# Second mixer: sample attention one slot forward, and output chunks loaded behind keys

## The chip, the cores and the metric

The kernel runs on one core of a Trainium2 chip. The metric is the device time of one execution in microseconds (us). TensorE (PE) multiplies, VectorE (DVE), ScalarE (ACT) and GpSimd (POOL) do the rest, and SyncE (SP) issues nearly all loads. Each engine works through its own instructions in the order in which they are written and waits at semaphores.

## What is computed

Two layers of a hybrid decoder for 256 prompt tokens and 64 sample tokens (8 sequences of 8): a mixer and a mixture of 16 experts in each layer, then a last norm. The change is in the second layer's mixer. Cut to what matters:

```
def odd_mixer(h, conv_prev, h0, pos, k_past, v_past, w_in, w_out, ...):
    proj = h @ w_in
    gy, xb, q, k, v = jnp.split(proj, ...)
    hc, conv_last, h_last = rglru(xb, conv_prev, h0, pos, ...)   # convolution, gates, scan
    yc = jax.nn.gelu(gy) * hc
    o = dilated_attn_prompt(q, k, v, rel_bias)                    # prompt, 8 heads
    o = dilated_attn_sample(q, concat([k_past, k]), concat([v_past, v]), rel_bias)   # sample
    y = jnp.concatenate([yc, o], axis=-1) @ w_out
```

The sample group reads 1024 old keys and values of each sequence from a cache in HBM; 256 of the 512 far ones and all 512 near ones are in use.

## The kernel before

**Tiles and chunks.** All products with weights are taken as three products of rounded parts. A chunk of 1 MB of weights is loaded by SP (`load_chunk`, L331), rounded by ACT (`split_hi`, L340, `w_hi`), and its rest is made by DVE (`split_lo`, L347, `w_lo`). The second mixer's input projection has 10 chunks, 20 tiles of 128 columns, two to a chunk: tiles 0 to 3 are queries, 4 to 7 keys, 8 to 11 values, 12 to 15 the convolution's input, 16 to 19 the gate branch. A tile is 24 matmuls (L355 to L357). Weight buffers are two, raw buffers three: a raw load waits until `w_lo` of the chunk three before is made, and `split_hi` until PE is through the tiles of the chunk two before. The output projection has 4 chunks (`AT_OUT1`) in the same buffers.

**Sample attention.** Sequences go in four pairs, 0 to 3. For each there are `sample_scores` (PE: far keys, near keys, own keys, L2738 and L2743), `sample_max` (DVE: three sums with the bias, L2462 to L2464, then a maximum), `sample_exp` (ACT, L2314), `sample_turn` (PE transposes, L2755), `sample_turned` (ACT copies, L2321), `sample_values` (PE, L2767 and L2772), `sample_masked` (DVE, L2476), `sample_out` (PE, L2778), `sample_kept` (DVE, L2482).

**Cache loads.** `KV_UNITS` is the order of 32 loads in 8 groups of four (two far of 0.5 MB, two near of 1 MB): keys 0, keys 1, values 0, keys 2, values 1, keys 3, values 2, values 3. The ring has four places, two far and two near, so that a group's loads go into places that the group before it has to leave (`kv_used`); SP issues them in its one order among the chunks (`load_kv`, L2253).

**Slots.** From tile 12 on each tile is followed by a slot: prompt scores of one head (L2701, L2702), the turn of the head before (L2711), values of the one before that (L2722 to L2724), and one or two steps of the sample. The same slots are written out on DVE (maximum, convolution of one row of channels in slots 12 to 15, norm, splits) and ACT (exponents, copies, gates). The gates (L2686) are two sets of four, in slots 16 and 17. Behind tile 19 stands a last stretch: the lru's scan on DVE, the gate product, and the splits `y_hi` and `y_lo`, on which the output projection waits (L2868). The counts `MIX1_TENSOR`, `MIX1_SCALAR` and `MIX1_VECTOR` give each step its place in its engine's semaphore and follow the written order.

**POOL.** It adds the masks to the biases once, stores values and keys as soon as tile 11 is evicted (L2983, L2984), and later the convolution's and lru's states. `conv(0)` on DVE writes over the values and waits for their store.

Of the kernel before, what the change touches and what calls it, by code (L numbers as in the profile page):

```python
# [27 lines left out]
HT = 4  # L28
# [49 lines left out]
def counted(*names):  # L78
# [6 lines left out]
MIX1_TENSOR = counted("v1_turned0", "v1_turned1", "v1_turned2", "p_scores0", "s_scores0",  # L85
                      "p_scores1", "p_turned0", "s_scores1",
                      "s_turned00", "s_turned01", "s_turned02", "p_scores2", "p_turned1", "p_out0", "s_values0",
                      "s_out0", "p_scores3", "p_turned2", "p_out1", "s_scores2",
                      "s_turned10", "s_turned11", "s_turned12", "p_scores4", "p_turned3", "p_out2", "gate0", "gate1", "gate2", "gate3", "s_values1",
                      "s_out1", "p_scores5", "p_turned4", "p_out3", "s_scores3", "gate4", "gate5", "gate6", "gate7",  # L90
                      "s_turned20", "s_turned21", "s_turned22", "p_scores6", "p_turned5", "p_out4", "s_values2",
                      "s_out2", "p_scores7", "p_turned6", "p_out5",
                      "s_turned30", "s_turned31", "s_turned32", "p_turned7", "p_out6", "s_values3", "p_out7", "s_out3")
MIX1_SCALAR = counted("lam_exp", "lam_ln", "v1_tok0", "v1_tok1", "v1_tok2", "p_exp0",
                      "s_exp0", "p_exp1", "p_tok0",
                      "s_tok00", "s_tok01", "s_tok02", "p_exp2", "p_tok1",
                      "s_exp1", "p_exp3", "p_tok2",
                      "s_tok10", "s_tok11", "s_tok12", "p_exp4", "p_tok3",
                      "s_exp2", "p_exp5", "p_tok4", "lru_tanh", "lru_exp",
                      "s_tok20", "s_tok21", "s_tok22", "p_exp6", "p_tok5", "lru_root",  # L100
                      "s_exp3", "p_exp7", "p_tok6", "gelu", "s_tok30", "s_tok31", "s_tok32", "p_tok7")
# [55 lines left out]
def decoder_layers(nc, ins, outs, stop=None):  # L157
    with ExitStack() as ctx:
# [2107 lines left out]
        def mix1_act(eng):  # L2266
# [56 lines left out]

            for t in range(V_DONE):
                chunk_after(t)
            eng.wait_ge(S("biases_made"), 1)
            vector_did(eng, "pads_zeroed")

            chunk_after(12)
# [57 lines left out]
        def mix1_dve(eng):  # L2387
# [787 lines left out]
```

## Time and profile before

| | us |
|---|---|
| median of 3 runs | 1141.65 (1141.34 to 1144.91) |
| the profiled execution | 1145.79 |
| its span, first to last instruction | 1144.0 |
| PE busy | 1076.3 (94%) |
| DVE busy | 804.7 (70%) |
| ACT busy | 640.1 (56%) |
| TensorE's granted clock, mean | 0.961 |

Times of the trace are us from the span's start. A line in order of time gives start, length, engine, line of the code, operation, output and input, count, and in brackets the idle time just before and what ended it. "issue" is time in which the engine waited for nothing that the profile shows. The slots of the second mixer lie at 662 to 776.

### The profile page before, as it was taken

How to read it: one execution, taken by the hardware profiler on the slowest of the kernel's cores; microseconds unless marked ns; L12 is line 12 of the kernel's file. 1: busy time of each engine (PE TensorE's matmuls, PEld its weight loads, DVE VectorE, ACT ScalarE, POOL GpSimd, SP SyncE). 2: the span in 40 equal slices, each digit the busy share in tenths (PEclk: the TensorE clock that was granted, in tenths of full speed). 3: DMA queues.
4: the chain of work that ended last, by engine and by line, in shares of the span. 5: the costliest groups of instructions: out<-in, count | busy, mean ns of one | idle time of the engine just before them, and what ended most of it. 6: DMA issues, size and time to landing. Idle time of an engine off the chain costs nothing.

```text
span 1144.0 us, 17555 instructions
## 1 busy us (share of the span) xinstructions
PE 1076.3 (94%) x7410; PEld 899.2 (79%) x7410; DVE 804.7 (70%) x901; ACT 640.1 (56%) x652; POOL 16.2 (1%) x23
## 2 busy tenths in 40 slices
PE   8999999999999999999967988889999999999996
PEld 8999889877688888888856956568768888888884
DVE  5358545475778989989852676374578898988983
ACT  4556223433666777777742332464367777777672
POOL 0000000000000000000003000000000000000000
PEclk9989999699999999999987989989999999999998
DMA  9332100225479999999926478562458999999961
GB/s 345 122 112 81 39 3 3 75 100 200 185 287 355 351 351 351 361 358 350 359 90 249 148 272 313 204 254 97 162 216 312 353 350 346 361 360 357 357 241 48
DMA packets 40324, 271.07 MB, mean 237 GB/s; under 512 B 5056, under 2 KB 5520, under 8 KB 9520
## 3 DMA queue, kind: packets, MB, share of 16 engines
q1 hardware_dynamic: 39616, 267.11, 63.2%
q0 software_dynamic: 624, 2.76, 0.6%
q8 instruction: 63, 1.03, 0.4%
q14 instruction: 21, 0.17, 0.0%
HBM read 265.78 MB, written 4.07 MB: 236 GB/s over the span
## 4 chain that ended last, share of the span: by engine, by line
PE 84%; DVE 6%; ACT 3%; DMA 3%; issue 3%; SPq 0%; DVEq 0%; ACTq 0%
PE ps L908 10%; PE ps L909 10%; PE ps L910 10%; PE ps L934 5%; PE ps L936 5%; PE ps L935 5%; PE ps L355 4%; PE ps L356 4%; PE ps L357 4%; PE ps L1716 3%; DMA arena<-in_k_near 3%; PE ps L946 1%; PE ps L921 1%; PE ps L947 1%; ACT w_hi L340 1%
## 5 line engine op out<-in xcount | busy, mean ns | idle before, releaser
L347 DVE TENSOR_TENSOR w_lo<-raw,w_hi 128x2048 fp32r<-128x2048 f32 x76 | 174.0, 2289 | 46.8 <-ACT w_hi L340 46.8
L340 ACT ACTIVATE w_hi<-raw 128x2048 fp32r<-128x2048 f32 x76 | 145.4, 1914 | 93.8 <-PE ps L357 38.0
L347 DVE TENSOR_TENSOR lo_more<-raw_more,hi_more 128x2048 fp32r<-128x2048 f32 x48 | 109.9, 2289 | 20.6 <-ACT hi_more L340 20.6
L347 DVE TENSOR_TENSOR w_lo<-raw_more,w_hi 128x2048 fp32r<-128x2048 f32 x48 | 109.9, 2290 | 15.6 <-ACT w_hi L340 15.5
L347 DVE TENSOR_TENSOR lo_more<-raw,hi_more 128x2048 fp32r<-128x2048 f32 x48 | 109.9, 2290 | 15.3 <-ACT hi_more L340 15.3
L340 ACT ACTIVATE hi_more<-raw 128x2048 fp32r<-128x2048 f32 x48 | 91.9, 1915 | 27.6 <-PE ps L910 27.6
L355 PE MATMUL ps<-h_hi,w_hi 128*128 128x320 f32 x320 | 103.2, 323 | 0.0
L340 ACT ACTIVATE w_hi<-raw_more 128x2048 fp32r<-128x2048 f32 x48 | 92.0, 1917 | 16.8 <-PE ps L936 16.8
L356 PE MATMUL ps<-h_lo,w_hi 128*128 128x320 f32 x320 | 101.0, 316 | 0.0
L357 PE MATMUL ps<-h_hi,w_lo 128*128 128x320 f32 x320 | 100.6, 314 | 0.0
L340 ACT ACTIVATE hi_more<-raw_more 128x2048 fp32r<-128x2048 f32 x48 | 91.9, 1914 | 11.4 <-PE ps L936 10.0
L908 PE MATMUL ps<-hi_more,h_hi 128*128 128x512 f32 x170 | 69.1, 406 | 0.0
L909 PE MATMUL ps<-lo_more,h_hi 128*128 128x512 f32 x170 | 67.6, 398 | 0.0
L910 PE MATMUL ps<-hi_more,h_lo 128*128 128x512 f32 x170 | 67.0, 394 | 0.0
L355 PEld LDWEIGHTS ps<-h_hi,w_hi 128*128 128x128 f32 x320 | 62.1, 194 | 2.7 <-issue 2.1
L356 PEld LDWEIGHTS ps<-h_lo,w_hi 128*128 128x128 f32 x320 | 62.1, 194 | 0.2
L357 PEld LDWEIGHTS ps<-h_hi,w_lo 128*128 128x128 f32 x320 | 62.1, 194 | 0.0
L908 PE MATMUL ps<-w_hi,h_hi 128*128 128x512 f32 x150 | 60.8, 405 | 0.0
L909 PE MATMUL ps<-w_lo,h_hi 128*128 128x512 f32 x150 | 59.6, 398 | 0.0
L910 PE MATMUL ps<-w_hi,h_lo 128*128 128x512 f32 x150 | 58.9, 392 | 0.0
L934 PE MATMUL ps<-w_hi,hid_hi 128*128 128x512 f32 x144 | 57.3, 398 | 1.4 <-DVE hid_lo L1094 1.4
L936 PE MATMUL ps<-w_hi,hid_lo 128*128 128x512 f32 x144 | 57.0, 396 | 0.0
(502 smaller groups left out, 2335.4 us busy)
## 6 DMA issues: line engine op xcount, KB each, us to landing
raw<-in_stream SPq DMA_DIRECT2D x125, 1024.0 KB, 7.0
raw_more<-in_stream SPq DMA_DIRECT2D x96, 1024.0 KB, 7.1
arena<-in_k_near SPq DMA_DIRECT2D x8, 1024.0 KB, 9.5
arena<-in_v_near SPq DMA_DIRECT2D x8, 1024.0 KB, 7.5
arena<-in_k_far SPq DMA_DIRECT2D x8, 512.0 KB, 5.2
arena<-in_v_far SPq DMA_DIRECT2D x8, 512.0 KB, 5.0
arena<-in_bias_prompt SPq DMA_DIRECT2D x1, 1536.0 KB, 7.7
xt<-in_x SPq DMA_DIRECT2D x2, 640.0 KB, 4.8
```

Source lines behind the costliest of these rows:

```text
L340: eng.activation(hi_slot(W_SLOT[c]), raw_chunk(c), ACT.Copy).then_inc(S("w_hi_made"), 1)
L347: eng.tensor_tensor(lo_slot(W_SLOT[c]), raw_chunk(c), hi_slot(W_SLOT[c]), ALU.subtract).then_inc(S("w_lo_made"), 1)
L355: eng.matmul(ps[:, bank, 0:T], hi[:, m, k, :], x_hi[:, k, :], start=(k == 0), stop=False)
L356: eng.matmul(ps[:, bank, 0:T], hi[:, m, k, :], x_lo[:, k, :], start=False, stop=False)
L357: mm = eng.matmul(ps[:, bank, 0:T], lo[:, m, k, :], x_hi[:, k, :], start=False, stop=(k == KT - 1))
L908: eng.matmul(out, xh, hi[:, k, :], start=(n == 0 and k == 0), stop=False)
L909: eng.matmul(out, xh, lo[:, k, :], start=False, stop=False)
L910: mm = eng.matmul(out, xl, hi[:, k, :], start=False, stop=(n == 1 and k == 3))
L934: eng.matmul(out, ht_hi[:, k, :], hi[:, k, :], start=(e % 4 == 0 and k == 0), stop=False)
L935: eng.matmul(out, ht_hi[:, k, :], lo[:, k, :], start=False, stop=False)
L936: mm = eng.matmul(out, ht_lo[:, k, :], hi[:, k, :], start=False, stop=(e % 4 == 3 and k == HT - 1))
L1716: mm = eng.matmul(at_head(bank, s, o), lhs[o:o + 64, s, :], rhs[o:o + 64, s, :], start=True, stop=True)
```

## The change

PE takes the sample scores of pair 0 behind tile 9 instead of behind tile 12, with an added wait for the evictions of the key tiles; DVE and ACT take their maximum and exponent there. Each other sample step moves forward by about one slot on PE, DVE and ACT: scores 1 to 3 from slots 13, 15 and 17 to 12, 14 and 16, values 0 to 3 from slots 14, 16, 18 and the end to 13, 15, 17 and 19, and the turns ahead of them. Output projections `sample_out` 0 to 2 keep their distance of one tile to the values. On SP the loads of output chunks 2, 0 and 1 move behind the cache groups 1, 2 and 4 (counted from 0), where before they stood ahead of group 1, behind group 2 and behind group 3. No instruction but the wait is added; none is taken out.

```diff
--- before.py
+++ after.py
@@ -82,31 +82,31 @@
...
-MIX1_TENSOR = counted("v1_turned0", "v1_turned1", "v1_turned2", "p_scores0", "s_scores0",
...
+MIX1_TENSOR = counted("s_scores0", "v1_turned0", "v1_turned1", "v1_turned2", "p_scores0", "s_scores1",
...
@@ -2323,6 +2323,7 @@
 
             for t in range(V_DONE):
                 chunk_after(t)
+            sample_exp(0)
             eng.wait_ge(S("biases_made"), 1)
             vector_did(eng, "pads_zeroed")
 
@@ -2330,30 +2331,31 @@
             v1_rows()
             prompt_exp(0)
 
+            sample_turned(0)
             chunk_after(13)
-            sample_exp(0)
+            sample_exp(1)
             prompt_exp(1)
             prompt_turned(0)
 
-            sample_turned(0)
             chunk_after(14)
             prompt_exp(2)
             prompt_turned(1)
 
+            sample_turned(1)
             chunk_after(15)
-            sample_exp(1)
+            sample_exp(2)
             prompt_exp(3)
             prompt_turned(2)
 
-            sample_turned(1)
             chunk_after(16)
             prompt_exp(4)
             prompt_turned(3)
             for j in range(HT):
                 gate_out(j)
 
+            sample_turned(2)
             chunk_after(17)
-            sample_exp(2)
+            sample_exp(3)
             prompt_exp(5)
             prompt_turned(4)
             for j in range(HT):
@@ -2362,20 +2364,18 @@
             eng.activation(lru_m, lru_a, ACT.Tanh, scale=-1.0).then_inc(S("mix1_scalar"), 1)
             eng.activation(lru_a, lru_a, ACT.Exp).then_inc(S("mix1_scalar"), 1)
 
-            sample_turned(2)
             chunk_after(18)
             prompt_exp(6)
             prompt_turned(5)
             vector_did(eng, "lru_square")
             eng.activation(lru_m, lru_m, ACT.Sqrt).then_inc(S("mix1_scalar"), 1)
 
+            sample_turned(3)
             chunk_after(19)
-            sample_exp(3)
             prompt_exp(7)
             prompt_turned(6)
             eng.wait_ge(S("in1_taken"), IN1_TILES)
             eng.activation(gy, gy, ACT.Gelu_apprx_tanh).then_inc(S("mix1_scalar"), 1)
-            sample_turned(3)
             prompt_turned(7)
             vector_did(eng, "yc_made")
             eng.activation(h_hi[:, 0:4, :], gy, ACT.Copy).then_inc(S("y_hi"), 1)
@@ -2574,6 +2574,8 @@
                 tile_out(t)
                 if t % 2:
                     split_lo(eng, AT_IN1 + t // 2 + 2)
+                if t == 9:
+                    sample_max(0)
 
             tile_out(12)
             prompt_max(0)
@@ -2581,7 +2583,7 @@
             eng.wait_ge(S("value_stored"), 16)
             conv(0)
             prompt_norm(0)
-            sample_max(0)
+            sample_max(1)
 
             tile_out(13)
             prompt_max(1)
@@ -2589,16 +2591,16 @@
             conv(1)
             prompt_norm(1)
             sample_queries(2)
-            sample_max(1)
+            sample_masked(0)
 
             tile_out(14)
+            sample_kept(0)
             prompt_max(2)
             conv(2)
             prompt_norm(2)
-            sample_masked(0)
+            sample_max(2)
 
             tile_out(15)
-            sample_kept(0)
             prompt_max(3)
             split_lo(eng, AT_IN1 + 9)
             conv(3)
@@ -2606,39 +2608,38 @@
             prompt_norm(3)
             prompt_kept(0)
             sample_queries(3)
-            sample_max(2)
+            sample_masked(1)
 
             tile_out(16)
+            sample_kept(1)
             prompt_max(4)
             prompt_norm(4)
-            sample_masked(1)
+            sample_max(3)
             lru_log()
 
             tile_out(17)
-            sample_kept(1)
             prompt_max(5)
             split_lo(eng, AT_OUT1)
             prompt_norm(5)
             prompt_kept(1)
-            sample_max(3)
+            sample_masked(2)
 
             tile_out(18)
+            sample_kept(2)
             lru_in()
             prompt_max(6)
             prompt_norm(6)
             lru_square()
-            sample_masked(2)
 
             tile_out(19)
-            sample_kept(2)
             prompt_max(7)
             split_lo(eng, AT_OUT1 + 1)
             prompt_norm(7)
             prompt_kept(2)
+            sample_masked(3)
             lru_scan()
             scalar_did(eng, "gelu")
             eng.tensor_tensor(gy, gy, lru_t, ALU.mult).then_inc(S("mix1_vector"), 1)
-            sample_masked(3)
             prompt_kept(3)
             sample_kept(3)
             vector_did(eng, "yc_made")
@@ -2738,6 +2739,8 @@
                             mm = eng.matmul(ps[32 * s:32 * s + 32, NEAR_BANK if half else FAR_BANK, 0:NEAR if half else FAR], qx[:, r, bb, 2 * jp + jj, :],
                                             keys[bb][:, 2 * jp + jj, :], start=(jj == 0), stop=(jj == 1))
                     mm.then_inc(S("kv_used"), 2)
+                if p == 0:
+                    eng.wait_ge(S("in1_taken"), 2 * HT)
                 for jj in range(2):
                     for s, bb, jp in STRIPS:
                         mm = eng.matmul(ps[32 * s:32 * s + 32, FAR_BANK, FAR:FAR + TS], qx[:, r, bb, 2 * jp + jj, :], k1[:, 2 * jp + jj, TP:T],
@@ -2786,64 +2789,65 @@
             norm_pe(eng, 2)
             for t in range(2, V_DONE):
                 in1_tile(t)
+                if t == 9:
+                    sample_scores(0)
 
             in1_tile(12)
             v1_turn()
             prompt_scores(0)
-            sample_scores(0)
-
+            sample_scores(1)
+
+            sample_turn(0)
             in1_tile(13)
             prompt_scores(1)
             prompt_turn(0)
-            sample_scores(1)
-
-            sample_turn(0)
+            sample_values(0)
+
             in1_tile(14)
+            sample_out(0)
             prompt_scores(2)
             prompt_turn(1)
             prompt_values(0)
-            sample_values(0)
-
+            sample_scores(2)
+
+            sample_turn(1)
             in1_tile(15)
-            sample_out(0)
             prompt_scores(3)
             prompt_turn(2)
             prompt_values(1)
-            sample_scores(2)
-
-            sample_turn(1)
+            sample_values(1)
+
             in1_tile(16)
+            sample_out(1)
             prompt_scores(4)
             prompt_turn(3)
             prompt_values(2)
             gates(0)
-            sample_values(1)
-
+            sample_scores(3)
+
+            sample_turn(2)
             in1_tile(17)
-            sample_out(1)
             prompt_scores(5)
             prompt_turn(4)
             prompt_values(3)
-            sample_scores(3)
+            sample_values(2)
             gates(1)
 
-            sample_turn(2)
             in1_tile(18)
+            sample_out(2)
             prompt_scores(6)
             prompt_turn(5)
             prompt_values(4)
-            sample_values(2)
-
+
+            sample_turn(3)
             in1_tile(19)
-            sample_out(2)
             prompt_scores(7)
             prompt_turn(6)
             prompt_values(5)
-
-            sample_turn(3)
+            sample_values(3)
+
             prompt_turn(7)
             prompt_values(6)
-            sample_values(3)
             prompt_values(7)
             sample_out(3)
 
@@ -2913,15 +2917,11 @@
                 eng.dma_start(to, ins[name]).then_inc(S("bias_loaded"), 16)
             for c in range(AT_IN1 + RAW_RING, AT_OUT1):
                 load_chunk(eng, c)
-            load_chunk(eng, AT_OUT1 + 2)
-            for n in range(KV_RING, 3 * KV_RING):
+            for n in range(KV_RING, len(KV_UNITS)):
                 load_kv(eng, n)
-            load_chunk(eng, AT_OUT1)
-            for n in range(3 * KV_RING, 4 * KV_RING):
-                load_kv(eng, n)
-            load_chunk(eng, AT_OUT1 + 1)
-            for n in range(4 * KV_RING, len(KV_UNITS)):
-                load_kv(eng, n)
+                for k, chunk in ((2, AT_OUT1 + 2), (3, AT_OUT1), (5, AT_OUT1 + 1)):
+                    if n + 1 == KV_RING * k:
+                        load_chunk(eng, chunk)
             for c in range(AT_OUT1 + RAW_RING, AT_MOE1 + RAW_RING):
                 load_chunk(eng, c)
             eng.wait_ge(S("out1_taken"), 1)
```

## Rows read from the trace of the kernel before

**Rows 1.** Busy time by long stretches: us, then each engine, TensorE's clock, DMA share, GB/s.
```profile
665.60:776.40 110.80, 91.12 (x778) 64.49 (x776) 69.40 (x177) 49.70 (x90) 1.08 (x2) 0.89 0.68 255
...
835.00:1118.00 283.00, 280.75 (x1273) 229.16 (x1273) 245.67 (x155) 201.41 (x140) 0.00 (x0) 1.00 0.89 329
```

**Rows 2.** Waits of PE, 600 to 800: waiting line, releaser: total, times, longest.
```profile
PE ps L2738 <- DMA arena<-in_k_near: 8.0, 3, 3.9
PE ps L2755 <- issue: 2.9, 1, 2.9
PE ps L2686 <- ACT arena L2290: 2.2, 1, 2.2
```

**Rows 3.** PE in order of time, slots 12 and 13: start, us, instruction, idle before.
```profile
667.90 2.79 PE L2738 MATMUL ps<-arena,hid 128*32 128x256 f32 x32
...
675.88 1.07 PE L2738 MATMUL ps<-arena,hid 128*32 128x256 f32 x16
680.83 3.64 PE L2738 MATMUL ps<-arena,hid 128*32 128x512 f32 x16 [3.87 <-DMA arena<-in_k_near]
...
686.25 1.73 PE L2755 MATMUL ps<-consts,arena 128*128 128x128 f32 x7 [1.36 <-DVE arena L2464]
```

**Rows 4.** ACT in order of time: two chunk splits, each behind its odd tile.
```profile
655.34 1.92 ACT L340 ACTIVATE w_hi<-raw 128x2048 fp32r<-128x2048 f32 x1 [5.12 <-PE ps L357]
662.38 1.92 ACT L340 ACTIVATE w_hi<-raw 128x2048 fp32r<-128x2048 f32 x1 [5.12 <-PE ps L357]
```

**Rows 5.** DVE in order of time: two splits, a masked product, a bias sum.
```profile
657.29 2.29 DVE L347 TENSOR_TENSOR w_lo<-raw,w_hi 128x2048 fp32r<-128x2048 f32 x1 [1.52 <-ACT w_hi L340]
...
698.34 0.48 DVE L2476 SCALAR_TENSOR_TENSOR arena<-ps,state,consts 128x256 f32<-128x256 f32 x1
...
704.46 2.28 DVE L347 TENSOR_TENSOR w_lo<-raw,w_hi 128x2048 fp32r<-128x2048 f32 x1
...
712.21 0.21 DVE L2464 TENSOR_TENSOR arena<-ps,arena 128x64 f32<-128x64 f32 x1
```

**Rows 6.** PE in order of time, slots 14 to 16.
```profile
694.51 2.80 PE L2767 MATMUL ps<-arena,h 128*32 128x256 f32 x48
...
704.31 1.07 PE L2738 MATMUL ps<-arena,hid 128*32 128x256 f32 x16
707.52 1.92 PE L2738 MATMUL ps<-arena,hid 128*32 128x512 f32 x16 [2.14 <-DMA arena<-in_k_near]
...
712.53 0.96 PE L2755 MATMUL ps<-consts,arena 128*128 128x128 f32 x7 [2.86 <-issue]
```

**Rows 7.** SP's queue in order of time; a line's length runs to its last issue.
```profile
659.61 7.37 SPq L331 DMA_DIRECT2D raw<-in_stream  x2
...
685.37 0.43 SPq L331 DMA_DIRECT2D raw<-in_stream  x1
...
697.37 0.80 SPq L2253 DMA_DIRECT2D arena<-in_k_near  x2
```

**Rows 8.** POOL in order of time: the store of the values.
```profile
663.11 0.57 POOL L2983 DMA_DIRECT2D out_value<-arena  x1 [37.69 <-DVE arena L2416]
```

**Rows 9.** DMA issues, 580 to 800: count, KB, median us to landing.
```profile
out_conv<-state POOLq DMA_DIRECT2D x1, 54.0 KB, 5.2
...
out_lru<-state POOLq DMA_DIRECT2D x1, 18.0 KB, 1.7
```

**Rows 10.** Busy time by short stretches, columns as in rows 1.
```profile
662.00:680.00 18.00, 14.95 (x137) 11.44 (x136) 14.83 (x34) 9.88 (x17) 1.10 (x2) 0.99 0.95 359
...
680.00:682.00 2.00, 1.17 (x8) 0.45 (x12) 1.89 (x7) 0.00 (x0) 0.00 (x0) 0.50 0.89 348
...
710.00:718.00 8.00, 5.47 (x29) 5.50 (x30) 3.57 (x11) 1.02 (x3) 0.54 (x1) 0.79 1.01 420
```

**Rows 11.** The chain that ended last, 640 to 780: start, us, what.
```profile
748.94 0.42 PE ps L2701 x2
...
774.69 1.76 issue
```

More of the change, by code:

```diff
@@ L84 @@
                       "gated_biased", "wkv_operands", "bonus_made", "yb_made", "gn_centred", "gn_turned", "gn_scaled", "ya_first", "ya_made")
-MIX1_TENSOR = counted("v1_turned0", "v1_turned1", "v1_turned2", "p_scores0", "s_scores0",
[L86 to L101, printed above, removed]
@@ L102 @@
[L102 to L109 removed]
+MIX1_TENSOR = counted("s_scores0", "v1_turned0", "v1_turned1", "v1_turned2", "p_scores0", "s_scores1",
+                      "s_turned00", "s_turned01", "s_turned02", "p_scores1", "p_turned0", "s_values0",
+                      "s_out0", "p_scores2", "p_turned1", "p_out0", "s_scores2",
+                      "s_turned10", "s_turned11", "s_turned12", "p_scores3", "p_turned2", "p_out1", "s_values1",
+                      "s_out1", "p_scores4", "p_turned3", "p_out2", "gate0", "gate1", "gate2", "gate3", "s_scores3",
+                      "s_turned20", "s_turned21", "s_turned22", "p_scores5", "p_turned4", "p_out3", "s_values2", "gate4", "gate5", "gate6", "gate7",
+                      "s_out2", "p_scores6", "p_turned5", "p_out4",
+                      "s_turned30", "s_turned31", "s_turned32", "p_scores7", "p_turned6", "p_out5", "s_values3",
+                      "p_turned7", "p_out6", "p_out7", "s_out3")
@@ new lines @@
+MIX1_SCALAR = counted("lam_exp", "lam_ln", "s_exp0", "v1_tok0", "v1_tok1", "v1_tok2", "p_exp0",
+                      "s_tok00", "s_tok01", "s_tok02", "s_exp1", "p_exp1", "p_tok0",
+                      "p_exp2", "p_tok1",
+                      "s_tok10", "s_tok11", "s_tok12", "s_exp2", "p_exp3", "p_tok2",
+                      "p_exp4", "p_tok3",
+                      "s_tok20", "s_tok21", "s_tok22", "s_exp3", "p_exp5", "p_tok4", "lru_tanh", "lru_exp",
+                      "p_exp6", "p_tok5", "lru_root",
+                      "s_tok30", "s_tok31", "s_tok32", "p_exp7", "p_tok6", "gelu", "p_tok7")
@@ new lines @@
+MIX1_VECTOR = counted("lam_abs", "lam_u", "pads_zeroed", "qx0", "qx1", "xe_lead", "s_biased0", "s_max0", "p_max0", "p_normed0", "s_biased1", "s_max1",
+                      "p_max1", "p_normed1", "qx2", "s_masked0",
+                      "attn_out0", "p_max2", "p_normed2", "s_biased2", "s_max2",
+                      "p_max3", "xc_made", "p_normed3", "p_kept0", "qx3", "s_masked1",
+                      "attn_out1", "p_max4", "p_normed4", "s_biased3", "s_max3", "log_a",
+                      "p_max5", "p_normed5", "p_kept1", "s_masked2",
+                      "attn_out2", "p_max6", "p_normed6", "lru_square",
+                      "p_max7", "p_normed7", "p_kept2", "s_masked3", "lru_kept", "yc_made", "p_kept3", "attn_out3")
```

8 lines of the change are left out of this document (removed).

## The prediction

> **What bounds the kernel now.** I read the stretches first. In the mixer's attention stretch, 665.6 to 776.4, TensorE (PE) is busy 91.1 of 110.8 us at a mean clock of 0.89; in the second expert layer it is busy 280.8 of 283 [rows 1]. So only the mixer has idle PE time to win, and what comes behind it is shifted whole: the span's end moves as the mixer's does. The waits of PE come next: near keys 8.0 us in three waits, the turn of sample scores 2.9, the gates 2.2 [rows 2]. PE's own lines put them in place: 3.87 us before the second sample scores and 1.36 before the turn behind them [rows 3], 2.14 and 2.86 around the third [rows 6].
>
> An idle stretch costs more than its length. From 680 to 682 the granted clock is 0.50, the lower level (1.2 GHz), after the idle 3.87 us, and the 16 near products take 3.64 us instead of 1.92 [rows 3, 6, 10]. After the idle 2.14 us there is no such loss [rows 6]. [...]
>
> **Part 1: first sample scores behind tile 9.** The ninth tile's end shows in ACT's split at 655.3; two tiles take 7.04 us, so one takes 3.52 [rows 4]. The scores cost 2.8 us for the cache products and about 0.1 to 0.4 more for the sample's own keys, 2.9 in all [rows 3]; tiles 10 to 12 run 2.9 later. Tile 12 ends at 655.1 + 2.9 + 3 x 3.52 = 668.6. The turned values and the first prompt scores take 2.3 (from tile 12's old end, 665.6, to the sample scores at 667.9 [rows 3]): 670.9. The second sample scores now stand here; their far part takes 1.07 [rows 3], so PE wants the near keys at 672.0.
>
> When do they land? SP issues them behind projection chunk 9, which went out at 659.6 [rows 7], when DVE had split chunk 6 (657.29 + 2.29 [rows 5]). That split waits for tile 9 and is not moved. So keys of pair 1 can't go out before 660.0 although their slots are free at 658. Flow started some 1.6 us after that issue; in 662 to 680, when requests followed one another, the core moved 359 GB/s [rows 10]. Chunk 9 and the group (two far halves of 0.52 MB, two near of 1.05) are 4.2 MB. Into this fall the stores of values and keys, 0.66 MB each, which POOL issues behind tile 11's eviction at 663.1 [rows 8], now 2.9 later. Before, they went ahead of these keys, which the first sample scores released at 670.8 [rows 3]; now they run beside them. The bounds: none of the stores goes ahead (4.2 / 0.36 = 11.7: 672.9 plus a tail of up to 1, so 673 to 674), or most of them do (1.1 MB more, 3 us later: 676 to 677). The row nearest to it is the 54 KB store of the convolution state: 5.2 us beside full loads, where a store of 18 KB without company took 1.7 [rows 9]. The two queues take turns, so I take 676.4.
>
> The Trainium skill (DMA: Bandwidth & Descriptors, section Queues, rings and completion order) says that each DMA engine goes round the queues that have work, a whole packet of some 9 to 17 descriptors at a time. By that rule the stores take their turn in full, which speaks for the later bound and against the change here; the row of the 5.2 us store agrees with taking turns.
>
> PE thus idles 4.4 us, the clock falls, and near and own products take 4.1 instead of 2.2: end at 680.5. Before, they ended at 684.9, but with tile 13, a prompt score and a prompt turn done, which from 670.8 to 675.9 took 5.0 [rows 3]. **Term 1: +0.5.** The hoisted scores gain nothing, because the key load was never waiting for them alone.
>
> **Part 2: value and key groups one slot forward, chunks behind keys.** DVE needs 1.2 us for the three bias sums ahead of the turn (the idle 1.36 [rows 3]), as before. Turn and tile 13 at the low clock, prompt score and turn: 689.1. Of the value group's bytes 9.7 MB have to move from 661.2 on (chunk 9, keys, stores, output chunk 2, values): 26.9 us, so 688.1. No wait. Sample values take 2.8 for 48 products and 56 are needed: 3.2 [rows 6]; end 692.3. Before, 697.7 with 5.6 us more work done (tile, prompt score, turn, values). **Term 2: -0.3, taken as 0.**
>
> Then the third scores. Output chunk 0 now stands ahead of their keys in SP's queue at a moment when it can't go: it waits until DVE has split projection chunk 8. In the old order it went out at 685.4 [rows 7], beside PE's tile 14, and flowed before the sample values freed their slots. DVE made the next such split 5 us behind its tile (704.46 + 2.28, tile 15 ended near 701.2 [rows 5, 6]); now tile 13 ends at 687.7, so the chunk goes at 692.4, just when the values free the key slots. Near keys landed 10.1 us after their issue at 697.4 (PE took them at 707.5 [rows 6, 7]); 1.05 MB ahead adds 1.05 / 0.36 = 2.9. PE has 6.6 us of work there (697.7 to 704.3) and 1.1 of far products [rows 6], and a new wait: the masked values for the output product come at DVE behind the convolution, 0.6 us after prompt norm; I make it 1.2 us late (a masked product took 0.48 [rows 5]). So the stall is 5.1 instead of 2.14 (+3.0), the wait +1.2, the lower clock in near products and next tile +2.0. **Term 3: +6.2.**
>
> From there on the new order is better. The scores' maxima no longer queue behind conv(3) and its copies at DVE, where their sums ended at 712.4 and held the turn 2.86 [rows 5, 6]; now 1.2: -1.7. The gates stand ahead of the fourth scores and, with their stall of 2.2 [rows 2], cover that group's load and output chunk 1: -1.9 of key wait (8.0 less 3.87 and 2.14 [rows 2, 3, 6]). The output product waits 1.3 for DVE again. Low clock in the tile behind, 1.6 before, is about the same or gone; the gates' half clock, 1.2, is likely gone. **Term 4: -4.0.**
>
> **Part 3: the tail.** From tile 18's end (748.9) to the first output projection (776.45) [rows 11] DVE and ACT form the chain: lru input, maximum, exponent, norm, square, root, split, last exponent, scan, gate product, two splits. PE has slack there, and before the change two of the sample's value products were in it. The third now stands ahead of tile 18, where PE is the chain: +3.2. The turn of scores 2 loses the second gates as cover of its bias sums: +1.2. **Term 5: +4.4.** In the tail itself the last masked values no longer wait for PE: about -0.6 once the added step for the third output is taken off. **Term 6: -0.6.** ACT turns sample scores 3 there in the time of their exponent: nothing. Taking the tail's work off PE frees nothing; if that cover were gone, it would be worth 3.2.
>
> **Sum.** 0.5 + 0 + 6.2 - 4.0 + 4.4 - 0.6 = +6.5. I take +6, as the half clock may end earlier than I let it. The profiled execution took 1145.8 (span 1144.0), 4 above the median 1141.65, and I carry the difference over: span 1150.0, median 1147.7.
>
> **Rivals.**
> *Same.* The stores stay out of the keys' way: keys at 673.5, an idle stretch of 1.5, no loss of clock, tile 13 done at 681.7, chunk 8 split at 686.2. Output chunk 0 then flows while PE multiplies values, and the third keys land near 702: a stall of 1. Term 1 is gone, the values at 688 (term 2) are the next wait, and term 3 keeps little. PE ends its products at 704.2. Tile 18 keeps its time if they end at 703.7 (709.7 before [rows 6], less the 5.6 of work not yet done, less terms 4 and 5, +0.4). So +0.5, with the tail's -0.6: -0.1, 1141.5. For it: all these loads have one queue. Against it: the 5.2 us store.
>
> *Faster.* The queue is never empty and runs at 420 GB/s, as in 710 to 718 [rows 10]. The values land at 685, and everything through the third keys (13.9 MB from 661.2) at 694 to 699; PE ends their products between 697.5 and 701, I take 699.5. Against 703.7 that is -4.2, with the tail's -0.6: -4.8, 1136.9. It decides if the third keys land before 701. Against it: the stretch of the first key group, stores among it, moved 359 GB/s [rows 10].
>
> *Slower still.* The low clock lasts as after the first wait, about 10 us, at both idle stretches, and holds whole tiles at twice their time: one more tile, +3.5 to +4, so 1152.
>
> The change does what it says in program order; that the keys are not really issued earlier than chunk 9 allows is part of the forecast.
>
> **How the numbers follow.** Forecast (+3.4 to +8) 0.42, same 0.28, faster 0.17, slower still 0.13. A measurement of this kernel tells about 0.3%, 3.4 us, from no change. The same case spreads from -3.4 to +3.4, and some of it and of the forecast's lower edge change places; faster by over 0.3% then is 0.19, within 0.32, slower 0.49. Range 1137 to 1152: it leaves out about half of the faster case and half of the slowest. The forecast's own range is 1144 to 1150.
>
> **What would show it.** PE's near products of the second scores at 675 to 677 with an idle 3 to 5 us (term 1; without it, the same case). Output chunk 0 issued within 1 us of the values' end and a key wait of 4 to 6 us at the third scores (term 3; an issue before 687 would refute it). No key wait at the fourth (term 4). From tile 18's end to the output projection 26 to 28 us as before (term 5; 23 would mean that PE was the bound in the tail). The prediction is wrong at its root if the third keys land before 701.

## The result, and the profile after

The changed kernel takes 1146.5 us (median of 20), the kernel before 1141.3 (20): ratio 1.0053, 95% interval 1.003 to 1.0075, or 3.4 to 8.6 us slower. The forecast was 1147.7, +6.

In the traces of this document the first tile behind the norm starts anywhere from 617.8 to 628.1 us, behind code that no experiment changes, so a span shows nothing here: the profiled execution of the changed kernel is the fastest of its 20, span 1138.5, and is shorter than that of before. Stages can be compared. The first line of each pair below is the mixer, from the first tile behind its norm to the first output projection; the second is output projection, norm and routing. Columns are as in rows 1: us, busy time of the five engines with counts, TensorE's clock, DMA share, GB/s. The kernel before:

```profile
626.67:776.45 149.78, 130.05 (x1042) 103.37 (x1041) 93.03 (x216) 64.60 (x101) 2.19 (x4) 0.92 0.62 227
776.45:834.94 58.49, 56.11 (x321) 45.92 (x322) 31.60 (x76) 25.53 (x42) 0.00 (x0) 1.00 0.33 127
```

The changed kernel, first trace:

```profile
617.90:769.04 151.14, 125.52 (x1043) 100.46 (x1041) 93.12 (x216) 64.26 (x101) 2.18 (x4) 0.95 0.60 225
769.04:829.44 60.40, 57.98 (x322) 47.80 (x322) 31.59 (x76) 25.53 (x42) 0.00 (x0) 0.97 0.32 123
```

The changed kernel, third trace:

```profile
617.77:775.36 157.59, 131.82 (x1042) 104.30 (x1041) 92.99 (x216) 64.52 (x101) 2.19 (x4) 0.90 0.58 216
775.36:835.93 60.57, 58.17 (x322) 47.98 (x322) 31.62 (x76) 25.56 (x42) 0.00 (x0) 0.96 0.32 122
```

With the traces taken later: the mixer took 149.8 and 149.7 before, and 151.1, 153.3 and 157.6 after (mean 154.0, +4.3); the stage behind it 58.5 and 58.5 before, 60.4, 60.9 and 60.6 after (+2.1). The sum, +6.4, lies inside the measured interval. Everything behind is the same, 309 us. So the change costs some 2 us at the output projection in each of the three traces, and 1 to 8 in the mixer, where the traces differ by the clock.

PE's waits of the changed kernel, grouped, answer rows 2 (first trace; us in all, count, longest; line numbers are a few higher than before: L2739 scores, L2758 turn, L2770 values, L2872 output projection):

```profile
PE ps L2739 <- DMA arena<-in_k_near: 6.9, 2, 3.6
PE ps L2872 <- issue: 5.1, 1, 5.1
```

Its timeline of PE answers rows 3 and 6 (start, us, in brackets the wait ahead and its releaser):

```profile
666.79 3.13 PE L2739 MATMUL ps<-arena,hid 128*32 128x512 f32 x16 [3.28 <-DMA arena<-in_k_near]
671.70 0.96 PE L2758 MATMUL ps<-consts,arena 128*128 128x128 f32 x7 [1.35 <-DVE arena L2464]
679.55 1.93 PE L2770 MATMUL ps<-arena,h 128*32 128x256 f32 x32 [1.04 <-DMA arena<-in_v_near]
693.16 1.92 PE L2739 MATMUL ps<-arena,hid 128*32 128x512 f32 x16 [3.60 <-DMA arena<-in_k_near]
696.62 0.95 PE L2758 MATMUL ps<-consts,arena 128*128 128x128 f32 x7 [1.31 <-issue]
```

The wait of the second pair's keys is nearly as long as before (3.28 against 3.87), that of the third is longer (3.60 against 2.14), that of the fourth is gone, and the one ahead of the output projection has grown from 1.76 (rows 11) to 5.1. Its view of the DMA issues (answering rows 8 and 9; KB, us from issue to landing) shows the two stores that run beside the second keys:

```profile
out_value<-arena POOLq DMA_DIRECT2D x1, 640.0 KB, 9.4
out_key<-arena POOLq DMA_DIRECT2D x1, 640.0 KB, 12.8
```

The kernel before, in the same view:

```profile
out_value<-arena POOLq DMA_DIRECT2D x1, 640.0 KB, 3.3
out_key<-arena POOLq DMA_DIRECT2D x1, 640.0 KB, 4.4
```

SP's queue in its timeline (answering rows 7) has the loads in order:

```profile
652.16 1.17 SPq L2253 DMA_DIRECT2D arena<-in_k_near  x2
...
680.70 0.33 SPq L331 DMA_DIRECT2D raw<-in_stream  x1
681.07 0.91 SPq L2253 DMA_DIRECT2D arena<-in_k_far  x2
682.02 1.20 SPq L2253 DMA_DIRECT2D arena<-in_k_near  x2
```

A store that took about 3 to 4 us before takes 9 to 13 beside the keys. Output chunk 0 goes out at 680.70, right ahead of the third keys.

DVE waits for the longer store too, since `conv(0)` writes over the values. Its timeline in the changed kernel:

```profile
666.92 0.64 DVE L2514 TENSOR_SCALAR arena<-arena,params 128x256 f32<-128x256 f32 x2 [2.96 <-DMA out_value<-arena]
```

From there DVE works without a gap to the last bias sum of the second scores, at 671.33, and PE's turn follows at 671.70.

### The profile page after: what moved, and what is told of

Same layout as the page of the kernel before. It is cut to its first block, busy times and chain, and to the rows that moved or that the text cites. A ratio compares the mean times of both kernels' runs of the same rounds, so it can differ in the third digit from the quotient of the medians.

```text
span 1138.5 us, 17555 instructions
## 1 busy us (share of the span) xinstructions
PE 1062.6 (93%) x7410; PEld 887.6 (78%) x7410; DVE 804.8 (71%) x901; ACT 639.6 (56%) x652; POOL 16.2 (1%) x23
## 4 chain that ended last, share of the span: by engine, by line
PE 81%; DVE 8%; ACT 4%; DMA 4%; issue 3%; SPq 0%; DVEq 0%; ACTq 0%
PE ps L908 11%; PE ps L909 10%; PE ps L910 10%; PE ps L934 5%; PE ps L936 5%; PE ps L935 5%; PE ps L355 3%; PE ps L356 3%; PE ps L357 3%; PE ps L1716 2%; DMA arena<-in_k_near 2%; DVE w_lo L347 1%; PE ps L946 1%; PE ps L921 1%; ACT w_hi L340 1%
## 5 line engine op out<-in xcount | busy, mean ns | idle before, releaser
L356 PEld LDWEIGHTS ps<-h_lo,w_hi 128*128 128x128 f32 x320 | 60.9, 190 | 0.2
L935 PE MATMUL ps<-w_lo,hid_hi 128*128 128x512 f32 x144 | 56.9, 395 | 0.0
```

The source lines that it names most:

```text
L356: eng.matmul(ps[:, bank, 0:T], hi[:, m, k, :], x_lo[:, k, :], start=False, stop=False)
L935: eng.matmul(out, ht_hi[:, k, :], lo[:, k, :], start=False, stop=False)
```

## The experiments

All ratios are to the kernel before on the same chip, with the 95% interval. "Mixer" is the stage above.

**1. The hoist alone.** The kernel before, with sample scores and maximum 0 behind tile 9 and chunk 2 behind key group 1.

```diff
                 in1_tile(t)
+                if t == 9:
+                    sample_scores(0)
...
             prompt_scores(0)
-            sample_scores(0)
...
-            load_chunk(eng, AT_OUT1 + 2)
-            for n in range(KV_RING, 3 * KV_RING):
+            for n in range(KV_RING, len(KV_UNITS)):
                 load_kv(eng, n)
+                for k, chunk in ((2, AT_OUT1 + 2), (3, AT_OUT1), (4, AT_OUT1 + 1)):
+                    if n + 1 == KV_RING * k:
+                        load_chunk(eng, chunk)
```

> The kernel before, with two parts of the change alone: sample scores and maximum of pair 0 behind tile 9, and output chunk 2 loaded behind key group 1. All other sample steps stay in their old slots. My theory: the hoist does release the key load some 7 us earlier; the change wins nothing with it because the second scores move forward by just as much. Left in slot 13 they find their keys there: the wait of 3.87 us and the half clock behind it go, keys 1 land near 667 to 668 after their tile's slot began, and the whole is 5 to 8 us faster than before (ratio 0.993 to 0.996). Rival: the load queue is the bound from the first group on (chunk 9, stores, values, chunk 0), so the wait only moves to the first values or the third scores: within 2 us of before (0.998 to 1.002).

Measured: 1.0023 (0.999 to 1.0055), mixer 152.9. The wait for the second pair's keys is gone, and two others stand in its place. The timeline of DVE in this kernel:

```profile
668.76 0.64 DVE L2514 TENSOR_SCALAR arena<-arena,params 128x256 f32<-128x256 f32 x2 [3.71 <-DMA out_value<-arena]
```

And that of PE:

```profile
672.39 0.90 PE L2712 MATMUL ps<-consts,hid 128*128 128x128 f32 x3 [4.21 <-DVE hid L2500]
681.40 0.96 PE L2758 MATMUL ps<-consts,arena 128*128 128x128 f32 x7 [4.09 <-DVE arena L2464]
```

conv(0) waits 3.71 us for the values' store, the prompt norm is queued behind it on DVE, PE's prompt turn waits 4.21 for that norm, and the turn of sample scores waits 4.09 for DVE, which reaches the second bias sums behind conv(1). The gain I expected is not there; the number is near the rival's, but not by its mechanism.

**2. Chunk 2 behind the keys, alone.** Only the last part of the diff above, on the kernel before.

> The kernel before with the load of output chunk 2 behind key group 1, nothing else. My theory: that chunk's 1 MB stood ahead of the second pair's keys and kept them 2 to 3 us; the wait of 3.87 us falls to about 1.5, the clock is not lowered, and the whole is 2 to 5 us faster (0.996 to 0.998). Rival: the keys are released by the sample scores only 4 us after that chunk went out, so it is mostly over by then and the order matters little: within 1 us of before.

Measured: 1.0002 (0.9967 to 1.0037), mixer 150.6, the key wait 3.96. The rival holds in its number. Its reason, that the chunk is mostly over when the keys are released, is argued and not measured.

**3. The old tail.** The changed kernel with `sample_values` 2 and 3, `sample_masked` 2 and 3 and `sample_out(2)` back in the old places.

```diff
             prompt_values(3)
-            sample_values(2)
             gates(1)
...
             prompt_values(4)
+            sample_values(2)
```

> The changed kernel, with the third and fourth sample values, their masking and outputs back in their old places (behind tile 18 and at the end). My theory (term 5): from tile 18's end on, DVE and ACT are the chain and PE has slack, so sample values 2 cost 3.2 us ahead of tile 18 and nothing behind it: tile 18 ends 3 us earlier than in the changed kernel, the tail stays at 26 to 28 us, and the whole is 2 to 4 us faster than the changed kernel (1.002 to 1.0035 of before). Rival: the place of these steps is indifferent, since the tail is PE's as well: the same as the changed kernel (1.005), with a tail 3 us longer.

Measured: 1.0118 (1.0083 to 1.0154), mixer 156.1. From tile 18's end to the output projection it takes 26.6 us, the changed kernel 27.0, the kernel before 27.5: the tail doesn't see whether PE has those products in it, as I had said. But the 3.2 us ahead of tile 18 don't come back either. ACT's timeline in this kernel:

```profile
741.53 1.91 ACT L340 ACTIVATE w_hi<-raw 128x2048 fp32r<-128x2048 f32 x1 [2.89 <-PE ps L357]
743.46 1.28 ACT L2314 ACT_TABLE_LOAD   x1
744.75 0.99 ACT L2314 ACTIVATE arena<-arena,state 128x832 f32<-128x832 f32 x1
...
747.10 1.28 ACT L2292 ACT_TABLE_LOAD   x1
748.40 0.95 ACT L2292 ACTIVATE attn_low<-ps,params 128x320 f32<-128x320 f32 x2
```

And PE's:

```profile
748.98 2.50 PE L2687 MATMUL ps<-arena 128*128 128x320 f32 x4 [4.14 <-ACT attn_low L2292]
```

The same line in the changed kernel:

```profile
736.78 1.34 PE L2687 MATMUL ps<-arena 128*128 128x320 f32 x4 [0.92 <-ACT attn_low L2292]
```

Without the values in front, the gates wait 4.14 us for ACT, which splits a chunk, loads two tables and takes two exponents in that slot, and the next products run at the low clock. A second chain lay right behind PE's: with the values or without, the gates go on 7.5 us behind tile 17's end (741.44 to 748.98 here, 729.23 to 736.78 in the changed kernel).

**4. Stores cut to a fortieth.** The changed kernel; most of the two outputs is left out.

```diff
-            eng.dma_start(outs["value"], v1)
+            eng.dma_start(outs["value"][:, 0:1, 0:32], v1[:, 0:1, 0:32])
```

The store of the keys is cut in the same way.

> The changed kernel with the stores of values and keys cut from 640 KB to 16 KB each (most of these two outputs is left out). My theory (term 1): the stores share the queue with the second pair's keys; without them the near keys land 10 to 11 us after their issue instead of 13.8, PE's idle stretch before them falls from 3.3 us to under 1, the clock is not lowered there, and the whole is 2 to 5 us faster than the changed kernel (1.001 to 1.0035 of before). Rival: reads and writes do not share, the keys are late because of projection chunk 9 alone: landing unchanged near 13.8 us, total as the changed kernel.

Measured: 1.0035 (1.0005 to 1.0064), mixer 148.1, 3 us under the shortest of the changed kernel. PE's timeline at the second scores:

```profile
671.81 1.92 PE L2739 MATMUL ps<-arena,hid 128*32 128x512 f32 x16 [1.15 <-DMA arena<-in_k_near]
```

The wait falls from about 3.2 to 1.15 and the products run at full clock. The traffic of the stores is shown to be 2 us of that wait. PE's turn behind these scores begins 50.8 us behind the first tile, 3.0 earlier than in the changed kernel, where DVE's wait of 2.96 us for the values' store stands ahead of it. In the total the two intervals overlap.

**5. The changed kernel again, three traces in all.**

> The changed kernel once more, for a second trace and more times. In its first trace the mixer (first tile behind the norm to the first output projection) takes 151.1 us against 149.8 before, and the output projection and routing behind it 60.4 against 58.5. Theory: these 3.3 us are the lasting part, and executions differ by clock drops in the attention slots: the second trace has the same waits (near keys of pairs 1 and 2 above 3 us, 5 us ahead of the output projection) and a mixer of 150 to 158. Rival: the first trace is typical and the rest of the difference comes from elsewhere in the span: mixer 150 to 152 again, total 1.003 to 1.0075 of before.

> The changed kernel, a third trace. Theory: same waits again, mixer 150 to 157, with low clock behind the third scores' wait in some executions. Rival: the mixer is 151 within half a microsecond and the second trace (153.3) was the exception.

Measured: 1.0079 (1.0045 to 1.0113); mixers 153.3 and 157.6, the second a little above its range. The waits are much the same, but that for the third keys was 2.42 us in the second trace, where I expected above 3; the clock is not the same. PE's timeline of the third trace, the third scores and the turn behind them, against 693.16 and 696.62 above:

```profile
695.82 3.64 PE L2739 MATMUL ps<-arena,hid 128*32 128x512 f32 x16 [3.84 <-DMA arena<-in_k_near]
701.20 1.73 PE L2758 MATMUL ps<-consts,arena 128*128 128x128 f32 x7 [1.31 <-issue]
```

After a wait of 3.60 us the products ran at 1.92 us in one execution, after 3.84 at 3.64 in another. In 690 to 710 the mean granted clock is 1.00 in the first trace, about 0.75 in the third, whose windows are (columns as above):

```profile
690.00:700.00 10.00, 6.05 (x56) 2.41 (x54) 4.43 (x16) 1.36 (x5) 0.00 (x0) 0.73 0.76 311
700.00:710.00 10.00, 8.80 (x56) 7.76 (x60) 4.52 (x12) 3.68 (x5) 0.00 (x0) 0.76 0.57 211
```

**6. The kernel before again.**

> The kernel before once more, for a second trace. Theory: its waits are the same as in the first (3.9, 1.4, 2.1, 2.9, 2.2, 1.9) and its mixer takes 148 to 152 us; between its executions the clock differs as between those of the changed kernel. Rival: its first trace held an unlucky low clock (680 to 690), and without that the mixer takes 145 or less, so that the change costs more than the two first traces say.

Measured: mixer 149.7, the same waits within 0.5 us. The rival falls: the two traces of before agree.

**7. Output chunk 0 behind the third keys**, on the changed kernel.

```diff
-                for k, chunk in ((2, AT_OUT1 + 2), (3, AT_OUT1), (5, AT_OUT1 + 1)):
+                for k, chunk in ((2, AT_OUT1 + 2), (4, AT_OUT1), (5, AT_OUT1 + 1)):
```

> The changed kernel with output chunk 0 loaded behind key group 3 (pair 2's keys) and not ahead of it. Theory (term 3): that 1 MB ahead of the third keys is 2.5 to 2.9 us of their wait of 3.6; the wait falls to about 1, and the mixer is 2 to 3 us shorter (148 to 149.5), total 1.002 to 1.0045. Rival: the keys wait for their slots and the length of their own 3 MB, and chunk 0 flows in the gap ahead of them: the wait stays at 3 to 4 us and nothing changes.

Measured: 1.0013 (0.9985 to 1.0041). PE's timeline at the third scores:

```profile
700.55 1.92 PE L2739 MATMUL ps<-arena,hid 128*32 128x512 f32 x16 [0.93 <-DMA arena<-in_k_near]
```

The wait for the third keys is 0.93 us instead of 2.4 to 3.8: chunk 0 was the larger part of it, as term 3 has it. The nearest trace of the changed kernel is the third, whose tile 13 ran as slowly (5.83 us, 5.80 here): there the wait is 3.84. The mixer of this trace is 151.3 and not 148 to 149.5; tile 13 at the low clock is 2.0 of it. The total is 5.9 us under that of the changed kernel timed beside it (1.0079 in experiment 5; the intervals do not touch) and cannot be told from the kernel before. Of the steps taken back one by one, this one alone brings the total that far.

**8. Filling the gap ahead of the output projection**, on the changed kernel.

```diff
             sample_out(3)
+            eng.wait_ge(S("w_lo_made"), AT_OUT1 + 2)
+            for _ in range(16):
+                eng.matmul(ps[:, 7, 0:T], hi_slot(W_SLOT[AT_OUT1])[:, 0:P], hi_slot(W_SLOT[AT_OUT1])[:, 0:T], start=True, stop=True)
```

> The changed kernel with 16 more products of no use (weights by weights into a free bank) where PE stands idle ahead of the output projection. Theory: the output projection begins at the low clock since PE is idle there for 5.1 us (1.8 before); with the products in the gap the projection and routing stage falls from 60.4 us to about 58.5, total 1.002 to 1.005. Rival: the clock had already fallen at the tail's earlier waits (1.6, 1.7 and 1.2 us) and doesn't come back for so little work: stage stays at 60 or more, or begins later by the products' time.

Measured, stage by stage:

```profile
625.48:782.38 156.90, 137.37 (x1059) 110.19 (x1057) 92.96 (x216) 64.73 (x101) 2.19 (x4) 0.89 0.58 217
782.38:840.87 58.49, 56.12 (x321) 45.94 (x321) 31.59 (x76) 25.55 (x42) 0.00 (x0) 1.00 0.33 126
```

The stage behind the mixer is back at 58.5 and at full clock, and the tail has not grown (27.0): the 2.1 us are the clock's. The total doesn't show the gain: 1.0101 (1.0063 to 1.0139), beside 1.0079 (1.0045 to 1.0113) for the changed kernel, so it is not shown to be slower either. In this trace tiles 13 and 15 run at the low clock, as in the third trace of the changed kernel; whether this kernel meets that more often is open.

The length of the gap is not all there is to it. With the old tail the gap is 1.76 us, and the stage took 58.5 in both traces of before and in experiments 1 and 11, but 60.05, 60.08 and 61.15 in experiments 2, 10 and 3. Experiment 2:

```profile
770.01:830.06 60.05, 57.64 (x321) 47.47 (x321) 31.60 (x76) 25.53 (x42) 0.00 (x0) 0.97 0.32 123
```

In the four at full clock PE had the low clock shortly before, in the last sample values (4.7 to 5.0 us), where DVE and ACT are the chain; in experiments 2 and 10 these took 2.80. PE's timelines, the kernel before and then experiment 2:

```profile
767.55 4.92 PE L2767 MATMUL ps<-arena,h 128*32 128x256 f32 x48 [1.14 <-ACT h L2321]
762.20 2.80 PE L2767 MATMUL ps<-arena,h 128*32 128x256 f32 x48 [0.77 <-ACT h L2321]
```

So the kernel before can pay at this place too; how often, its two traces don't tell.

**9. Filling the key waits**, on the changed kernel: 14 products of no use between far and near part of scores 1 and 2.

```diff
+                    if half == 0 and p in (1, 2):
+                        idle = hi_slot(W_SLOT[AT_IN1 + 5 + p])
+                        for _ in range(14):
+                            eng.matmul(ps[:, TURN_S_BANK, 0:T], idle[:, 0:P], idle[:, 0:T], start=True, stop=True)
```

> The changed kernel with 14 products of no use between the far and the near part of the second and third sample scores, that is in the idle stretches before the near keys (3.2 and 2.4 to 3.7 us in the traces of the changed kernel). Theory: of the loss the larger part is not the waits but the low clock that follows them in some executions (688 to 692 and 695 to 702 in the second trace, 0.5): with the stretch filled the waits for keys stay as long in sum but turn, tile 13 and tile 15 run at full clock, and the whole is 2 to 5 us faster than the changed kernel beside it (1.001 to 1.004 of before). Rival: the clock falls elsewhere as well and the added products only delay the near parts: as the changed kernel or slower (1.005 to 1.008).

Measured: 1.0061 (1.0029 to 1.0093), mixer 153.9. As the rival: both near parts run at the full clock (1.9 us), but the turn behind the first then waits 3.08 us for DVE and the low clock comes there. PE's timeline:

```profile
679.05 1.73 PE L2762 MATMUL ps<-consts,arena 128*128 128x128 f32 x7 [3.08 <-DVE arena L2464]
```

The scores end 50.9 us behind the first tile, 0.9 to 1.5 earlier than in the changed kernel, and the turn begins at 54.0 all the same (53.8 to 54.0 there): DVE comes from its wait for the values' store. What the clock alone costs could not be separated in this way.

**10. The hoist with DVE put in order.** Experiment 1, with the keys' store issued behind the key tiles and `sample_max(1)` and `sample_max(2)` ahead of `conv(1)` and `conv(3)`.

```diff
+            eng.wait_ge(S("in1_taken"), 2 * HT)
+            eng.dma_start(outs["key"], k1).then_inc(S("rows_stored"), 16)
             eng.wait_ge(S("in1_taken"), V_DONE)
...
             split_lo(eng, AT_IN1 + 8)
+            sample_max(1)
             conv(1)
```

> The kernel before with the hoisted first scores and output chunk 2 behind key group 1 (as in the experiment with the hoist alone), and with what that run showed to eat its gain put aside: the keys' store goes out right behind the key tiles, so that the values' store, on which conv(0) waits, meets less traffic; and DVE takes the sample maxima of pairs 1 and 2 ahead of conv(1) and conv(3). Theory: with the hoist the bound had moved from the keys' landing to DVE (4.2 us at the first prompt turn behind conv(0), 4.1 and 3.4 at the turns of sample scores behind the maxima); with these gone the mixer takes 141 to 146 us instead of 152.9, and the whole is 3 to 8 us faster than before (0.993 to 0.997). Rival: the next key loads simply wait in their place, as they are released later by as much as the first came earlier: mixer 149 to 151, total within 0.3% of before.

Measured: 0.9973 (0.9945 to 1.0000), mixer 144.9, 4.8 us less than before. Of the hoist's two new waits, the first prompt turn's stays (3.84), the sample turn's falls from 4.09 to 1.38. The early store of the keys did not help: the values' store still takes 9.6 us (9.9 in experiment 1), so what was gained is DVE's order. The mixer speaks against the rival; the total, whose interval holds its 0.3%, does not. In this trace 1.6 us are lost again at the output projection (60.08).

**11. One step further**: `prompt_norm(0)` ahead of `conv(0)`, chunks 0 and 1 behind groups 3 and 4.

```diff
             prompt_max(0)
+            prompt_norm(0)
             tensor_did(eng, "v1_turned2")
             eng.wait_ge(S("value_stored"), 16)
             conv(0)
-            prompt_norm(0)
```

> The experiment with DVE's order once more (hoisted first scores, other sample steps in their old slots, keys' store early, maxima of pairs 1 and 2 ahead of the convolutions), and with two more of what the traces showed: DVE norms the first prompt scores ahead of conv(0) and its wait for the values' store, and output chunks 0 and 1 load behind key groups 3 and 4. Theory: the 3.8 us at the first prompt turn and about 2.4 of the 3.3 at the third scores' keys go, the mixer takes 139 to 142 us (144.9 in that experiment, 149.8 before), total 0.988 to 0.994. Rival: the first prompt turn only hands its wait to the second scores' maximum, which needs DVE behind conv(0) all the same: mixer 143 to 145, total as that experiment, 0.997.

Measured: 0.9978 (0.9953 to 1.0004), mixer 146.4. The rival holds in its mechanism, with a mixer 1.4 us above its range: the prompt turn no longer waits, and the sample turn waits 4.64 us in its place, for the bias sums that DVE does behind conv(0) and a chunk's split, in PE's timeline of this kernel:

```profile
679.26 1.73 PE L2758 MATMUL ps<-consts,arena 128*128 128x128 f32 x7 [4.64 <-DVE arena L2464]
```

The other half of the theory failed as well: with chunk 0 behind the third keys their wait is 3.06 us, against 3.28 in experiment 10, and not 2.4 less. There the chunk had gone out 8 us ahead of these keys (686.51, the keys at 694.86), and not right ahead of them as in the changed kernel.

Experiments 10 and 11 are faster than both kernels in the mixer, in one trace each; against the kernel before the intervals of the total only just reach 1.

## Why the prediction was right, and where it was not

The direction and the size of the total were right, +5.2 us against +6. The mixer lost 1.4, 3.5 and 7.8 us against +6.5, and some terms were wrong. The loss against the kernel before can be read at five places of each trace; at the first two, 5.6 us are added for work that the changed order has not yet done there (us, from the first tile; three traces):

| loss up to | forecast | trace 1 | trace 2 | trace 3 |
|---|---|---|---|---|
| third scores' end (terms 1 to 3) | +6.7 | 0.0 | +1.2 | +4.7 |
| fourth scores' end (term 4) | +2.7 | -4.2 | -2.0 | +2.3 |
| tile 18's end (term 5) | +7.1 | +1.9 | +4.1 | +8.3 |
| output projection's start (term 6) | +6.5 | +1.4 | +3.5 | +7.8 |
| behind output projection and routing | +6.5 | +3.3 | +6.0 | +9.9 |

**Term 1 was right in its mechanism, but not complete.** SP issued the keys right behind chunk 9, at 660.0 on the clock of before, as forecast; they run beside the stores on POOL's queue, and PE took them up at 675.3 to 675.6, where the forecast had 676.4. The wait was 3.0 to 3.3 us against 4.4, and the loss at the second scores' end -0.7 to -1.4 against +0.5. The stores' 9.4 and 12.8 us, and the 1.15 us wait with the stores cut, are the numbers. The rule of the Trainium skill weighed in the prediction (DMA: Bandwidth & Descriptors, Queues, rings and completion order), that queues with work take turns, agrees with them; how much goes in one turn no run here shows. What the forecast did not have is that the values' store holds DVE as well: the turn behind these scores came 53.8 to 54.0 us behind the first tile in all three traces, though the scores ended at 51.8 to 52.5, and even at 50.9 in experiment 9. So a key wait shorter by a microsecond would have gained little here; with the stores cut both go. The sentence that the hoisted scores "gain nothing, because the key load was never waiting for them alone" gave too narrow a reason: left in their old slots the second scores find their keys, and DVE is then the bound (experiments 1, 10 and 11).

**Term 2** held but for the first trace, where PE waited 1.04 us for the values.

**Term 3 was right in its cause and too high in its size.** Chunk 0 ahead of the third keys is shown by experiment 7: 0.93 us in place of 2.4 to 3.8. From the values' end to the third scores' end the loss was 1.5, 3.7 and 4.7 us against 6.2, and the sign that I had named, a key wait of 4 to 6 us, was not met. The sum counts one thing twice: the wait of the masked product (+1.2) stands ahead of the key wait and shortens it by as much, so that by its own numbers the stall beside it is 3.9 and not 5.1. Trace 3 has 0.81 and 3.84, and trace 1, with no wait of the masked product, 3.60. The chunk's split was taken as 5 us behind its tile, where the row gives 5.5; it came after 4.5. The low clock behind the key wait, which I counted as certain (+2.0), comes in some executions only: of the 6.4 us between traces 1 and 3, 3.6 arise behind that wait, and 2.8 ahead of it, where tile 13 ran 5.83 us in trace 3 and 3.77 in trace 1.

**Term 4** (-4.0) was measured as -4.2, -3.1 and -2.4: the fourth key wait is gone, and the turn's 2.86 us fell to 1.3. Where tile 15 ran at the low clock less of it was left.

**Term 5** (+4.4) was measured as +6.0 in each trace, but its mechanism was wrong, and that the number came near is luck. The step that failed is "The third now stands ahead of tile 18, where PE is the chain: +3.2". ACT is the chain there: with the third value products moved back, the gates' wait for ACT grew from 0.92 to 4.14, by just those 3.2 us (experiment 3). Before, the fourth scores and their key wait filled the same time (733.95 to 741.89); moved ahead, they leave ACT's work bare, and the value products only fill the wait. I had looked at PE and not asked what ACT could deliver in that slot. The turn's wait was 1.3, as forecast.

**Term 6** (-0.6) was measured as -0.5, and the tail as 27.0 us in all three traces, where 26 to 28 was named as the test.

**What was missing** is a seventh term. I took everything behind the output projection's start as shifted whole. With the sample's last products moved ahead, PE stands idle 5.1 to 6.6 us there instead of 1.8, and the projection starts at the low clock: 0.74 in its first 8 us, 1.00 before. That is 1.9 to 2.4 us in every trace of the changed kernel, against the two traces of before; with the short gap it can come as well (experiment 8). So the forecast's sum was right partly by luck: in the mean of the three traces terms 1 to 3 came out 4.7 lower than counted, and term 5 (1.6), term 4 (0.8) and this missing loss (2.1) made up for it. The first 8 us of the projection, the kernel before and the changed kernel's first trace, columns as above:

```profile
776.00:784.00 8.00, 7.55 (x51) 7.58 (x52) 1.82 (x3) 0.00 (x0) 0.00 (x0) 1.00 0.01 2
769.00:777.00 8.00, 7.96 (x41) 7.99 (x42) 1.41 (x2) 0.00 (x0) 0.00 (x0) 0.74 0.01 2
```

Of the rivals, "faster" asked for the third keys before 701 on the clock of before: they came at 701.9 to 704.7. "Same" asked for stores out of the way; with the stores cut the mixer was indeed 148.1, but the total stayed above that of before (1.0005 to 1.0064).

What stays open: how much of the loss is clock alone (experiment 9 did not separate it), and what decides in which stretch the low clock comes.

## What to carry to other kernels

Loading earlier was worth something here only where the consumer did not move forward by as much. Before moving a group of steps, ask for each engine what it would be late with next: here DMA, DVE and ACT each stood within 1 to 4 us of being the bound, and a shorter wait for one only showed the next. Work that fills PE's wait for another engine's chain is best left where it is, since taking it away only bares the wait. An engine made idle just ahead of a dense stage can pay for it there with its clock. A weight chunk of 1 MB that nobody waits for yet belongs behind the load that is waited for, if it would go out right ahead of it: that took 1.5 to 2.9 us from a wait (experiment 7), and almost nothing where the chunk had gone out 2 or 8 us earlier (experiments 2 and 11). And a store beside a full load queue delays whoever waits for the store, not only whoever waits for the loads.

## What the runs showed of the hardware

A TensorE wait of about the same length is followed by the low clock in one execution and not in the next (3.60 us: 1.92 for the next products; 3.84 us: 3.64; but 2.42 us: 2.54), and with the tiles that ran at the low clock the mixer of one and the same program differs by 6.4 us between traces. After a wait of 1.76 us the output projection began at full clock in four traces, where the values shortly before it had run at the low clock, and fell to a mean of 0.79 in its first 8 us in two where they had not. Two stores of 640 KB on POOL's queue took 9.4 and 12.8 us beside a full load queue, 3.3 and 4.4 in the kernel before, and held DVE, which was waiting for one of them, by 3 to 4 us.
